# Expert weights in four gate/up slots and two down slots, with two gather buffers

### Which function is being tuned?

```python
def hier_moe(h, w_rg, b_rg, w_re, b_re, e_gate, e_up, e_down):
    hf = h.reshape(-1, D)                                  # 544 rows of 1024
    ...
    y = jnp.zeros(hf.shape, f32)
    for e in range(N_EXPERTS):                             # 32
        hid = jax.nn.silu(hf @ e_gate[e]) * (hf @ e_up[e]) # 1024 -> 256
        y = y + comb[:, e:e + 1] * (hid @ e_down[e]).astype(f32)
```

### What was edited?

Each of the three whole slots is split by kind: gate and up weights have four slots of their own, down weights two. The extra 2048 words of a partition that this takes come from two gather buffers (four become two) and from half of the scratch for dynamic DMA descriptors. Ahead of the blocks the gate and up weights of blocks 0 to 3 and the down weights of blocks 0 and 1 are loaded. The gate and up weights of block b + 4 are then issued after the gate and up products of block b, and the down weights of block b + 1 after the down products of block b - 1. The gather of block b + 2 follows the turning of block b. The routing tables move into the place of the normed rows, so that VectorE waits for the stores of four tiles of them before it routes; some buffers behind the experts move.

```diff
-C_AT = M_AT + 9728
+C_AT = M_AT + 7680
+GU_SLOT, DN_SLOT = 8192, 4096
...
-NG = 4
-NW = 3
+NG = 2
+NGU, NDN = 4, 2
...
-        load_gate_up(sp, 2, 2, gate_up_loaded[2])
-        load_down(sp, 2, 2, down_loaded[2])
-
-        for b in range(NW, E_PAIRS + 1):
-            if b < E_PAIRS:
-                sp.wait_ge(S["gate_up_ready"], b - NW + 1)
-                load_gate_up(sp, b % NW, b, gate_up_loaded[b % NW])
-            if b > NW:
-                sp.wait_ge(S["block_ready"], b - NW)
-                load_down(sp, (b - 1) % NW, b - 1, down_loaded[(b - 1) % NW])
+        for b in range(2, NGU):
+            load_gate_up(sp, b, b, gate_up_loaded[b])
+
+        for b in range(E_PAIRS - 1):
+            if b + NGU < E_PAIRS:
+                sp.wait_ge(S["gate_up_ready"], b + 1)
+                load_gate_up(sp, b % NGU, b + NGU, gate_up_loaded[b % NGU])
+            if b:
+                sp.wait_ge(S["block_ready"], b)
+                load_down(sp, (b + 1) % NDN, b + 1, down_loaded[(b + 1) % NDN])
...
         dve.wait_ge(shared["logits_taken"], NTILE)
+        dve.wait_ge(S["x_stored"], 16 * (NCHOICE - 2))
...
-    nc = _bacc.Bacc("TRN2", target_bir_lowering=False, num_devices=1)
+    nc = _bacc.Bacc("TRN2", target_bir_lowering=False, num_devices=1, dynamic_dma_scratch_size=8192)
```

More of the change, by code:

```diff
@@ L94 @@
 WO_AT = MERGED_AT + KD * T
-C_AT = M_AT + 9728
+C_AT = M_AT + 7680
+GU_SLOT, DN_SLOT = 8192, 4096
 HN_AT = M_AT
 HT2_AT = HN_AT + NTILE * D
-NARENA = C_AT + SLOT
+NARENA = C_AT + 2 * GU_SLOT
 class Arena:
@@ L254, in mixer @@
     small_turned, small_taken = sem("small_turned"), sem("small_taken")
-    consts_loaded = sem("consts_loaded"); identity_loaded = sem("identity_loaded"); table_warm = sem("table_warm"); vectors_loaded = sem("vectors_loaded"); x_loaded = [sem(f"x_loaded{n}") for n in range(NTILE)]
+    consts_loaded = sem("consts_loaded"); identity_loaded = sem("identity_loaded"); table_warm = sem("table_warm"); vectors_loaded = sem("vectors_loaded"); x_loaded = shared["rows_loaded"]
     gain_loaded = sem("gain_loaded"); shift_state_loaded = sem("shift_state_loaded"); pool_state_loaded = sem("pool_state_loaded"); low_rank_loaded = sem("low_rank_loaded"); pool_mix_loaded = sem("pool_mix_loaded")
@@ L320, in mixer @@
     x0 = BIG[:, 5 * W8:5 * W8 + NTILE * D].rearrange("p (n d) -> p n d", n=NTILE)
-    (w_out_loaded, residual_loaded, x1_ready, states_stored, output_squares_ready, sample_states_loaded, merged_ready,
+    (w_out_loaded, x1_ready, states_stored, output_squares_ready, sample_states_loaded, merged_ready,
      sample_pe_done, sample_act_done, sample_dve_done, sample_pool_done) = [
-        sem(n) for n in ("w_out_loaded residual_loaded x1_ready states_stored output_squares_ready sample_states_loaded merged_ready "
+        sem(n) for n in ("w_out_loaded x1_ready states_stored output_squares_ready sample_states_loaded merged_ready "
                          "sample_pe_done sample_act_done sample_dve_done sample_pool_done").split()]
@@ L387, in sync @@
             src = a["x_prompt"][0, n * P:(n + 1) * P, :] if n < 4 else a["x_sample"].rearrange("b t d -> (b t) d")
-            sp.dma_start(x0[0:ROWS[n], n, :], src).then_inc(residual_loaded, 16)
+            sp.dma_start(x0[0:ROWS[n], n, :], src).then_inc(x_loaded[n], 16)
         load_for_experts(sp, a, kept, router_inputs_loaded)
@@ L872, in add_product @@
             n, q = g // 2, g % 2
+            dve.wait_ge(x_loaded[n], 32)
             dve.wait_ge(w_out_product, g + 1)
@@ L900, in take_logits @@
             v.scalar_tensor_tensor(Lg[0:r, n, :], bank[2 + n % 2][0:r, 36 * n:36 * n + 36], ss[0:r, n:n + 1], bias[0:r, :], ALU.mult, ALU.add).then_inc(logits_taken, 1)
-        dve.wait_ge(residual_loaded, 16 * NTILE)
         dve.wait_ge(router_inputs_loaded, 16 * 7)
@@ L1357, in experts @@
     hid = [misc([P, DE]) for _ in range(2)]
[L1358 to L1370, removed]
+    gu_at = [0, GU_SLOT, C_AT, C_AT + GU_SLOT]
+    dn_at = [2 * GU_SLOT, 2 * GU_SLOT + DN_SLOT]
+    gate_up_weights = [arena.at(x, [P, GU_SLOT]).rearrange("p (e x) -> p e x", e=2) for x in gu_at]
+    down_weights = [arena.at(x, [P, DN_SLOT]).rearrange("p (e x) -> p e x", e=2) for x in dn_at]
+    behind = [arena.room(x, x + GU_SLOT) for x in gu_at]
+    wproj = behind[0]([P, 2, D])
+    pin = behind[0]([P, NTILE, PLE])
+    gf = behind[0]([P, D])
+    pT = behind[0]([P, 2, T])
+    WG = behind[1]([P, KD, D])
+    yg = [behind[2]([P, 2, D]) for _ in range(NTILE - 1)] + [behind[0]([P, 2, D])]
+    PP = behind[3]([P, NTILE, D])
+    sq = behind[3]([P, 2, D])
+    sgp = [behind[3]([P, 512]) for _ in range(2)]
+    hTn = arena.at(M_AT, [P, KD, T])
     cst, wr, gffn, gple, bias = kept
@@ L1373, in experts @@
     ident = c_("ident")
-    routing = arena.room(HT2_AT, C_AT)
+    routing = arena.room(HN_AT, HN_AT + (NTILE - 1) * D)
     row_hot = routing([P, 10, P])
     stacked, strips = routing([P, NPAIR]), routing([P, P])
-    rt = routing([P, 2860])
+    rt = routing([P, 2600])
     keep = shared["keep"]
@@ L1417, in experts @@
              "row_marks_ready rows_may_move rows_taken rows_turned sigmoid_ready silu_ready store_indices_copied table_ready "
-             "table_summed x_stored y_ready y_stored strips_summed strips_taken tiles_summed rate_ready").split()
+             "table_summed last_x_stored x_stored y_ready y_stored strips_summed strips_taken tiles_summed rate_ready").split()
     S = {n: sem(n) for n in names}
@@ L1422, in experts @@
     logits_ready = shared["logits_ready"]
-    gate_up_loaded = [sem(f"gate_up_loaded{k}") for k in range(NW)]
-    down_loaded = [sem(f"down_loaded{k}") for k in range(NW)]
+    gate_up_loaded = [sem(f"gate_up_loaded{k}") for k in range(NGU)]
+    down_loaded = [sem(f"down_loaded{k}") for k in range(NDN)]
     rows_gathered = [sem(f"rows_gathered{k}") for k in range(NG)]
     rows_stored = [sem(f"rows_stored{k}") for k in range(2)]
-    rows_fetched = [sem(f"rows_fetched{k}") for k in range(NTILE)]
+    rows_fetched = shared["rows_loaded"]
     def weights_of(name, pair):
@@ L1433, in load_gate_up @@
         for q, name in ((0, "expert_gate"), (1, "expert_up")):
-            sp.dma_start(weights[w][:, :, 2048 * q:2048 * q + 2048], weights_of(name, pair).rearrange("e (p k) f -> p e (k f)", k=KD)).then_inc(done, 16)
+            sp.dma_start(gate_up_weights[w][:, :, 2048 * q:2048 * q + 2048], weights_of(name, pair).rearrange("e (p k) f -> p e (k f)", k=KD)).then_inc(done, 16)
     def load_down(sp, w, pair, done):
-        sp.dma_start(weights[w][:, :, 4096:6144], weights_of("expert_down", pair).rearrange("e (p k) m -> p e (k m)", k=2)).then_inc(done, 16)
+        sp.dma_start(down_weights[w], weights_of("expert_down", pair).rearrange("e (p k) m -> p e (k m)", k=2)).then_inc(done, 16)
     def load_gate_half(sp, q):
@@ L1458, in sync @@
             for i in range(2):
-                sp.dma_start(hd[i * T + n * P:i * T + n * P + ROWS[n], :], HN[0:ROWS[n], n, :]).then_inc(S["x_stored"], 16)
-        load_gate_up(sp, 2, 2, gate_up_loaded[2])
-        load_down(sp, 2, 2, down_loaded[2])
-        for b in range(NW, E_PAIRS + 1):
-            if b < E_PAIRS:
-                sp.wait_ge(S["gate_up_ready"], b - NW + 1)
-                load_gate_up(sp, b % NW, b, gate_up_loaded[b % NW])
-            if b > NW:
-                sp.wait_ge(S["block_ready"], b - NW)
-                load_down(sp, (b - 1) % NW, b - 1, down_loaded[(b - 1) % NW])
+                sp.dma_start(hd[i * T + n * P:i * T + n * P + ROWS[n], :], HN[0:ROWS[n], n, :]).then_inc(S["x_stored" if n < NTILE - 1 else "last_x_stored"], 16)
+        for b in range(2, NGU):
[7 more added lines that the diff above has]
+                load_down(sp, (b + 1) % NDN, b + 1, down_loaded[(b + 1) % NDN])
         sp.wait_ge(S["block_ready"], E_PAIRS - 2)
@@ L1485, in sync @@
                 e = sp.value_load(ieo[0:1, bass.ds(i - E_PAIRS, 1)], min_val=0, max_val=E_PAIRS - 1)
-                load_gate_up(sp, 0, e, S["extra_weights_loaded"])
+                load_gate_up(sp, NGU - 1, e, S["extra_weights_loaded"])
                 load_down(sp, 0, e, S["extra_weights_loaded"])
@@ L1512, in gpsimd @@
         pool.wait_ge(logits_ready, NTILE)
-        pool.wait_ge(S["x_stored"], 16 * NCHOICE)
+        pool.wait_ge(S["x_stored"], 16 * (NCHOICE - 2))
+        pool.wait_ge(S["last_x_stored"], 32)
         pool.wait_ge(S["table_ready"], 1)
@@ L1770, in combine @@
             r = ROWS[n]
-            dve.wait_ge(rows_fetched[n], 16)
+            dve.wait_ge(rows_fetched[n], 48)
             for i in range(2):
@@ L1846, in products_gate_up @@
                 for e in range(2):
-                    gu = weights[w][:, e, 0:4096].rearrange("p (q k f) -> p q k f", q=2, k=KD)[:, :, k, :]
+                    gu = gate_up_weights[w][:, e].rearrange("p (q k f) -> p q k f", q=2, k=KD)[:, :, k, :]
```

(13 more changed lines are left out.)

### What does the profiler show before the change?

How to read it: one execution, slowest core, us unless ns; L and a number is a source line. 1 busy time by engine, 2 the same in 40 slices (tenths; PEclk the granted TensorE clock), 3 DMA queues, 4 the chain that set the end, 5 groups by cost and what they waited for, 6 DMA issues and landing times.

```text
span 947.7 us, 10975 instructions
## 1 busy us (share of the span) xinstructions
PE 834.4 (88%) x4638; PEld 532.1 (56%) x4638; DVE 331.1 (35%) x560; ACT 174.2 (18%) x305; POOL 106.5 (11%) x134
## 2 busy tenths in 40 slices
PE   5999999999989988989999992799988788878995
PEld 4877888788877878468774551333333233333441
DVE  4226666589003431518231137111101010116333
ACT  3214320000023310032001111011101101034333
POOL 0001364100200040300000000111100100000000
PEclk9999999999997996799999995799998999899898
DMA  9220222212420020031909427599999999873010
GB/s 252 81 87 25 67 67 75 82 49 94 131 68 1 3 68 2 28 90 45 318 25 425 172 89 277 178 408 420 419 420 420 421 420 422 361 262 140 23 44 28
DMA packets 71757, 165.99 MB, mean 175 GB/s; under 512 B 7834, under 2 KB 48102, under 8 KB 59413
## 3 DMA queue, kind: packets, MB, share of 16 engines
q1 hardware_dynamic: 65661, 151.52, 42.6%
q0 software_dynamic: 6048, 13.77, 4.8%
HBM read 155.41 MB, written 17.90 MB: 183 GB/s over the span
## 4 chain that ended last, share of the span: by engine, by line
PE 81%; DVE 6%; issue 5%; ACT 4%; DMA 3%; SPq 0%; POOL 0%; POOLq 0%; ACTq 0%; DVEq 0%
PE PB L984 36%; PE PB L1848 13%; PE PQ L1856 6%; PE PQ L1227 6%; PE PQ L1956 5%; PE PB L1841 2%; DMA arena<-yd 2%; PE PQ L1053 1%; PE PB L1172 1%; PE PQ L1201 1%; DVE arena L1773 1%; PE PQ L1233 1%; PE PB L1252 1%; PE PB L1871 1%; PE PB L1094 1%
## 5 line engine op out<-in xcount | busy, mean ns | idle before, releaser
L984 PE MATMUL PB<-arena 128*128 128x272 f32 x1472 | 348.2, 398 | 6.7 <-ACT arena L550 1.8
L984 PEld LDWEIGHTS PB<-arena 128*128 128x128 f32 x1472 | 280.6, 192 | 71.4 <-ACT arena L550 3.7
L1848 PE MATMUL PB<-arena 128*64 128x512 f32 x512 | 126.9, 652 | 30.5 <-issue 28.4
L1848 PEld LDWEIGHTS PB<-arena 128*64 128x64 f32 x512 | 42.4, 150 | 103.8 <-issue 103.2
L1746 DVE TENSOR_TENSOR arena<-arena,PB 128x256 f32<-128x256 f32 x16 | 6.7, 421 | 198.6 <-ACT arena L1565 198.6
L1956 PE MATMUL PQ<-arena 128*128 128x512 f32 x128 | 59.1, 616 | 4.9 <-DVE arena L1654 4.9
L1856 PE MATMUL PQ<-arena 128*64 128x512 f32 x256 | 58.4, 598 | 1.1 <-ACT arena L1569 1.1
L1227 PE MATMUL PQ<-arena 128*128 128x512 f32 x128 | 56.2, 594 | 1.6 <-DVE arena L869 1.6
L1956 PEld LDWEIGHTS PQ<-arena 128*128 128x128 f32 x128 | 24.8, 198 | 35.9 <-issue 30.2
L1227 PEld LDWEIGHTS PQ<-arena 128*128 128x128 f32 x128 | 23.9, 190 | 29.8 <-issue 27.7
L1510 POOL DMA_INDIRECT yd<-arena,idxT x16 | 16.1, 1005 | 209.7 <-ACT arena L1576 199.8
(11 more groups left out here) (332 smaller groups left out, 831.1 us busy)
## 6 DMA issues: line engine op xcount, KB each, us to landing
arena<-in_expert_gate SPq DMA_DIRECT2D x16, 2048.0 KB, 27.2
arena<-in_expert_up SPq DMA_DIRECT2D x16, 2048.0 KB, 33.2
arena<-in_expert_down SPq DMA_DIRECT2D x16, 2048.0 KB, 33.1
arena<-in_w_in SPq DMA_DIRECT2D x34, 512.0 KB, 4.0
arena<-in_x_prompt SPq DMA_DIRECT2D x8, 512.0 KB, 10.9
arena<-in_w_out SPq DMA_DIRECT2D x1, 4096.0 KB, 13.8
hd<-arena SPq DMA_DIRECT2D x8, 512.0 KB, 3.6
arena<-in_w_ple_gate SPq DMA_DIRECT2D x2, 2048.0 KB, 11.6
```

Of the source, the lines that this page charges most:

```text
L984: last = pe.matmul(PB[n % 2][:, h, 0:HT], w, x[:, h * HT:(h + 1) * HT], start=(k == 0), stop=(k == len(ops) - 1))
L1848: last = pe.matmul(bank[2][64 * e:64 * e + 64, :].rearrange("p (q f) -> p q f", q=2), xgT[x][:, k, 64 * e:64 * e + 64], gu, start=(k == 0) ...
```

### How long did it take before?

| what | value |
|---|---|
| median of three runs | 949.81 us |
| profiled execution, span | 947.7 us |
| PE busy | 834.4 us (88%) |
| DVE busy | 331.1 us (35%) |
| ACT busy | 174.2 us (18%) |
| POOL busy | 106.5 us (11%) |
| hardware DMA queue | 151.52 MB, 42.6% of 16 engines |
| software DMA queue (gathers and stores) | 13.77 MB, 4.8% |

### What was predicted before the run?

It took the loop through the gather to bound the blocks: 17.5 us each for blocks 3 to 13, 14 for the last two, 25 us later in all, with clock 28 us; 978 us, between 960 and 994.

### What happened to the run time?

Change in run time: +4.3%.

The changed kernel takes 986.33 us (median of 4 runs, 984.97 to 989.28) against 948.12 us for the kernel before (4 runs, 943.41 to 950.01): a ratio of 1.0427, 95% interval 1.0394 to 1.0461, or 38.2 us more. The profiled executions span 987.5 us and 947.7 us.

A forecast was written before the change was run, and what follows sets the result against it.

The forecast's parts named there:

- The loop through the gather: Blocks 3 to 13: down products, store, gather, landing and turning take 18.6 us a block under full transfers, 17.5 us taken.
- The transfers' own 17 us a block: Expert blocks: 6.3 MB of weights and about 0.8 MB of rows at 421 GB/s take some 17 us.
- Landing shortens as the transfers lose their backlog: Gathers in the blocks: with fuller stalls, landing shortens somewhat from 10.4 us, so 17.5 us a block instead of 18.6.
- 14 us for each of the last two blocks: End of the blocks, where only down weights are left to load: 14 us a block instead of 17.5 us.
- Some clock on top: TensorE in the blocks: stalls may cost granted clock, raising the loss from 25 us to 28 us.
- The turning of block 3 at 636 us: Start of the loop: turning of block 3's gathered rows goes from 629.4 to about 636 us.
- 21 us of work behind that of block 15: After block 15's turning, at about 840 us: remaining work takes 21 us where it took 27.5 with waits.
- The wait of the routing for stored rows: Routing ahead of the blocks: waiting for the stored rows should cost nothing much.
- The 5 us that 2.1 MB loaded ahead should be worth: Weight slots: 2.1 MB more loaded ahead of the blocks is worth 5 us at 421 GB/s.
- the rival: Blocks: gathers land fast, earlier loading keeps its 5 us, time 945 us; chances 0.05 faster by over 1%, 0.08 within 1%.
- The way to the other side: Gathers under lighter load land near 3.7 us, loop closes in 12 us, 945 us; chances 0.05 faster, 0.08 within 1%.

### Why was the prediction right in its direction and its loop, and short by 8 us?

The main cause is the number of gather buffers together with the place of the gather in GpSimd's order. With two buffers the gather of block b + 2 is issued behind the store of block b - 1, which waits for the down products of that block; and TensorE, working in order, can't reach the next down products before it has turned the gathered rows. That closes a loop of 18.4 us a block, where TensorE's own work takes 12.1 and where, with the weights setting the pace before the change, blocks 8 to 14 started 16.7 us apart. It is shown from both sides: two gather buffers alone in the kernel before made it 988.93 us against 945.61, and the changed kernel with the gather issued ahead of the store took 950.75 us, with two buffers all the same.

- *The loop through the gather, a forecast of 18.6 us a block under full transfers and about 17.5 us in practice:* right as the path that sets the pace. The 12 rounds took 18.4 us each, and TensorE waited 60.2 us for the rows gathered in them. That 18.4 lies so near the full price of 18.6 is luck: the landing came out 2.0 us shorter than in that sum (8.4 against 10.4 us), and the work of TensorE in the loop 1.9 us longer.
- *The transfers' own 17 us a block:* nearly right, from a wrong size. The forecast gave a block 0.8 MB of gathered and stored rows, about a sixteenth of the software queue's 13.77 MB in the whole kernel; the gathers and stores of the experts moved only 8.92 MB of it, 0.56 MB a block. At 421 GB/s that gives 16.3 us, and the trace before has 16.7.
- *Landing shortens as the transfers lose their backlog:* right; it fell from 10.4 us in the median to 7.5, and DMA throughput from 420 to 366 GB/s between 640 and 820 us.
- *14 us for each of the last two blocks, where only down weights are left:* wrong. These rounds took 18.35 and 16.78 us, 7.1 us more together. The landing in them was still 7.47 and 6.94 us, though the DMA share was 0.38 over these 20 us: SyncE issues a load of 2 MB of down weights when the down products are done, some 2 us ahead of the store, so each gather meets one. While the two gathers were on their way the share was 0.74 and 0.75, and in the 6.5 us after the first of them it was 0.00. Light on average was not light at that moment.
- *Some clock on top, 3 us in all:* this term was mis-sized, and it is the main miss. Turning and down products, 4.7 us at full clock, took 6.57 us on average inside the loop: 1.9 us in each of 12 rounds, 23 us. The short landing hid part of it, so that the first ten rounds together were only 10.6 us over (185.6 against 175).
- *The turning of block 3 at 636 us, and 21 us of work behind that of block 15:* 634.17 us, and 22.5 us. The first looks early, but this execution also began its gathers 4.1 us earlier; counted from there it was 2.3 us late. *The wait of the routing for stored rows costs nothing much:* right; the first gather came 96.7 us after the first expert load, against 96.6 before.
- *The 5 us that 2.1 MB loaded ahead should be worth:* counted for the rival alone, and not found even there. With the gather issued ahead of the store, and so the loop gone, the kernel was still 0.45% slower than the one before. In that trace the down weights stand last in the order of loads; TensorE waits 31.2 us for them, and after the last such wait it has 32 us of work left instead of 18.7.
- *The way to the other side, gathers that land near their minimum:* the mechanism exists. Without the later weight loads they landed in 4.1 us and the round closed in 12.59 us. But it needs idle DMA engines, and here the loads that share them kept coming.

The forecast was 28 us and the measured loss 38.2 us. In the profiled executions, counted from the first gather's issue to the end of the last down products, the forecast comes to 272 us and the changed kernel took 290.5: 10.6 us more in the first ten rounds, 7.1 in the last two, 2.3 ahead of block 3 and 1.5 behind block 15, less the 3 us that were set aside for the clock. That is 18.5 us, 8 more than the 10 by which the time was missed. Half of these 8 is that the profiled execution of the kernel before came to its first gather 4.1 us later; the rest is rounding in the forecast, 1 us of shorter work behind the experts and the spread between executions.

### What carries over to other kernels?

Count the lookahead of a rotating buffer not in buffers but in the time between the moment its refill can be issued and the moment it is needed, and look at what the issuing engine does in between: here a gather that takes 10 us had nearly three blocks with four buffers, and only 7.5 us of TensorE's work with two, since it stood behind a store that waited for a later stage. Issuing the refill as soon as its buffer is free gave back almost all of it with no memory. Before taking buffers from a small transfer to give them to a large one, price the small one with the large one running beside it.

### What did the runs show of the hardware?

The same gathers, of up to 128 rows and 68 on average, landed in 4.1 us in the median with the later weight loads left out of the changed kernel (share of the DMA engines 0.10 to 0.19), and in 10.4 us beside weight loads at 421 GB/s in the kernel before. The 16 gathers and 16 stores carry only 8.92 MB of the kernel's 166. They are on another queue than the weights, and that did not keep them from landing late. The Trainium skill says in DMA: Bandwidth & Descriptors, section Queues, rings and completion order, that each DMA engine goes round between the queues that have work for it, a packet at a time. The longer landing beside the loads, 10.4 against 4.1 us, agrees with engines that both queues share; no run here shows in which order an engine serves them.

TensorE's clock made the loop longer than its parts are at full clock. Windows of the changed kernel around one turning, the down products behind it and the next block's products (stretch; busy PE, PEld, DVE, ACT, POOL; granted clock, DMA share, GB/s):

```profile
690.40:694.30 3.90, 3.84 (x14) 2.30 (x16) 1.29 (x2) 0.00 (x0) 0.00 (x0) 0.50 1.00 422
694.30:697.80 3.50, 3.50 (x15) 0.90 (x12) 0.00 (x0) 0.09 (x1) 0.00 (x0) 0.79 0.85 360
697.80:705.60 7.80, 7.32 (x34) 2.31 (x33) 0.02 (x1) 1.66 (x4) 2.02 (x2) 1.00 0.87 315
```

After an idle time of 5.69 us the granted clock is 0.50, the lower level of 1.2 GHz, for the turning and part of the down products, which take 1.94 and 5.29 us; by the next gate and up products it is at 1.00 again. In the next round the idle time was 1.95 us, and the same work took 1.13 and 3.61 us. In the other eleven rounds, after idle times of 2.94 to 7.47 us, the two took 6.4 to 7.4 us together. So the slow clock fell on just the two pieces of TensorE's work that lie in the loop, and hardly on the 7.09 us of gate and up products that don't. Before the change it was the other way round: the waits stood ahead of the gate and up products, and over all blocks these took 126.9 us against 115.8 after, the turning 19.3 against 25.7 and the down products 58.4 against 75.3.
